# Low parts of weight blocks on GpSimd, and 24 modulation blocks summed by VectorE, in a two-layer block kernel

### Which function is being tuned?

```python
# first layer
u = rmsnorm(x) ; proj = u @ a_w_in                      # xb, gate: 2048 x 4096
r = sigmoid(xblk @ w_r + b_r); i = sigmoid(xblk @ w_i + b_i)   # gates
y = (scan(a, b) * silu(gate)) @ a_w_out                 # aout: 2048 x 2048
h = x + rmsnorm(y); h = h + sigmoid(h @ ple_w_gate) * (p @ ple_w_proj)
# second layer
mod   = silu(c)     @ w_mod + b_mod                     # 2048 x 12288, one vector
mod_c = silu(c_ctx) @ w_mod + b_mod                     # the first third is used
p_i, p_ff, p_fb, p_q, p_g, p_cv, p_cg, p_gc, p_gh = split(modulate(rmsnorm(x)) @ w_in)
y_h = (rmsnorm(hgrn_bidir(...)) * silu(p_g)) @ hgrn_out_w      # hout
y_c = silu(layer_norm(axial_dwconv(p_cv * sigmoid(p_cg)))) @ conv_pw_w   # pw
x = x + ga_m * rmsnorm((sigmoid(p_gc) * y_c + sigmoid(p_gh) * y_h) @ w_out)
x = x + ga_f * rmsnorm(square(relu(modulate(rmsnorm(x)) @ mlp_w1)) @ mlp_w2)
```

### Which lines change?

In the first layer (`a_in` but its first four tiles, `a_gates`, `a_out`) and in the stretch from q to hout (`w_in` tiles 24 to 39 and 56 to 71, `pw`, `hout`) every second weight block has its low part written by GpSimd and not by VectorE. The other low parts stay on VectorE. Column groups 1, 2 and 3 of the modulation, 24 blocks, become "v" blocks; group 0 and the second half of group 4 stay "p" blocks. The "v" blocks of the first layer are placed anew: one behind every second xb tile from the fourth, one behind every gate tile, one or two behind every aout tile. GpSimd now follows the common order of steps, so its sums of squares stand at their places in it. The two banks of "p" rows change places.

```diff
+SHARED = {"a_in": ((4, 32),), "a_gates": ((0, 4),), "a_out": ((0, 16),), "w_in": ((24, 40), (56, 72)), "pw": ((0, 16),), "hout": ((0, 16),)}
...
-    mods = [i for i in range(192) if i // 8 not in (0, 1, 2, 3, 4, 20)]
+    mods = [i for i in range(192) if i // 8 not in (0, 4, 20)]
...
-    spread = list(range(32)) + list(range(36, 40))
+    spread = list(range(8)) + list(range(36, 40))
...
             add("xb", "a_in", 2 * j + n)
-            if j > 2 and n:
-                add_spread()
+            add_mod(int(j > 2 and n), 64)
...
         add("gate", "a_in", 16 + j)
...
-        if j % 2:
-            add_spread()
-        add_mod(int(j % 2 or j == 14), 64)
+        add_mod(1, 64)
     for j in range(16):
         add("aout", "a_out", j)
         if j % 3 == 0:
             add_spread()
-        add_mod(1, 64)
+        add_mod(1 + int(j % 4 == 1), 64)
...
+        if b["of"] == "w":
+            shared = any(lo <= b["index"] < hi for lo, hi in SHARED.get(b["name"], ()))
+            b["low"] = "pool" if shared and b["n"] % 2 else "vector"
+            count[b["low"]] += 1
+            b["low_n"] = count[b["low"]]
...
     def row_bank(n):
-        return (6, 4)[n % 2]
+        return (4, 6)[n % 2]
...
             else:
-                w.wait_ge(w_lo, n + 1)
+                w.wait_ge(*low_done(n))
...
-            if what == "low":
+            if what == "low" and blocks[a[0]]["low"] == "vector":
                 low_part(*a)
...
     def pool_program(pool):
         w = Once(pool)
+        def low_part(i, k):
+            w.wait_ge(w_hi, k + 1)
+            pool.tensor_tensor(WL[:, k % NB, :], WF[:, i % NF, :], raw(WH[:, k % NB, :]), ALU.subtract).then_inc(w_lp, 1)
...
+        for what, *a in steps:
+            if what == "low" and blocks[a[0]]["low"] == "pool":
+                low_part(*a)
+            elif what == "evac" and a[0][0] == "aout":
+                add_square(0, a[0][1])
```

More of the change, by code:

```diff
@@ L177, in timetable @@
     assert not mods and not spread
-    count = {"w": 0, "v": 0, "p": 0}
+    count = {"w": 0, "v": 0, "p": 0, "vector": 0, "pool": 0}
     for b in blocks:
@@ L619, in build @@
     s_x = [sem(f"s_x{q}") for q in range(len(XPIECES))]
-    w_hi, w_lo, prod, mod_v, mod_p = (sem(n) for n in ("w_hi", "w_lo", "prod", "mod_v", "mod_p"))
+    w_hi, w_lo, w_lp, prod, mod_v, mod_p = (sem(n) for n in ("w_hi", "w_lo", "w_lp", "prod", "mod_v", "mod_p"))
     free = [sem(f"free{g}") for g in range(GBANKS)]
@@ L768, in sg_done, with low_done @@
         return sg_v, n + 1
+    weights = [b for b in blocks if b["of"] == "w"]
+    def low_done(k):
+        b = weights[k]
+        return (w_lp if b["low"] == "pool" else w_lo), b["low_n"]
     def freed(i):
         b = blocks[i]
-        return {"w": w_lo, "v": mod_v, "p": mod_p}[b["of"]], b["n"]
+        return low_done(b["n"] - 1) if b["of"] == "w" else ({"v": mod_v, "p": mod_p}[b["of"]], b["n"])
     def mod_blocks(cg):
@@ L2145, in pool_program, with add_square @@
         w = Once(pool)
-        pool.memset(ONES[:, :], 1.0).then_inc(ones_ok, 1)
-        for group in range(4):
-            if group == 3:
+        def low_part(i, k):
+            w.wait_ge(w_hi, k + 1)
+            pool.tensor_tensor(WL[:, k % NB, :], WF[:, i % NF, :], raw(WH[:, k % NB, :]), ALU.subtract).then_inc(w_lp, 1)
+        def add_square(group, ft):
+            if 0 < ft < 15:
+                w.wait_ge(sq, 16 * group + ft + 1)
+                w.wait_ge(acc, 14 * group + ft - 1)
+                pool.tensor_tensor(ACC, ACC, SQ[ft % 2], ALU.add).then_inc(acc, 1)
+        pool.memset(ONES[:, :], 1.0).then_inc(ones_ok, 1)
+        shares = [(at, width) for at, width, by in LAST if by == "p"]
+        for what, *a in steps:
[3 more added lines that the diff above has]
+                add_square(0, a[0][1])
+            elif what == "after" and a[0] == "pleg" and a[2] == 3:
+                add_square(1, a[1])
+            elif (what == "after" and a[0] == "wout" and a[2] == 2) and ("wout", a[1]) not in WHOLE:
+                add_square(2, a[1])
+            elif what == "add_y2" and a[0] == 0:
                 w.wait_ge(st_cp, 1)
@@ L2151, in pool_program @@
                 w.wait_ge(s_back, 16)
-                for n, (at, width) in enumerate((at, width) for at, width, by in LAST if by == "p"):
+                for n, (at, width) in enumerate(shares):
                     y = YO1[:, at:at + width, :]
@@ L2156, in pool_program @@
                     pool.tensor_tensor(XT2[:, at:at + width, :], XT2[:, at:at + width, :], y, ALU.add).then_inc(x3_p, 1)
[L2157 to L2167, removed]
+            elif what == "evac" and a[0][0] == "mlp2" and a[0][1][0] == 3:
+                add_square(3, a[0][1][1])
+            elif what == "finish":
+                w.wait_ge(y2_s, 1)
+                w.wait_ge(st_cp, 2)
+                for n, (at, width) in enumerate(shares):
+                    y = YO2[:, at:at + width, :]
+                    pool.tensor_tensor(y, y, rs_b(RSTD[0], width), ALU.mult).then_inc(p_own, 1)
+                    w.wait_ge(p_own, len(shares) + n + 1)
+                    pool.tensor_tensor(y, y, XT2[:, at:at + width, :], ALU.add).then_inc(out_p, 1)
     blk = ctx.enter_context(nc.Block())
```

### What does the profiler show before the change?

How to read it: one execution, slowest core, us unless ns; L and a number is a source line. 1 busy time by engine, 2 the same in 40 slices (tenths; PEclk the granted TensorE clock), 3 DMA queues, 4 the chain that set the end, 5 groups by cost and what they waited for, 6 DMA issues and landing times.

```text
span 2089.8 us, 31175 instructions
## 1 busy us (share of the span) xinstructions
PE 2052.2 (98%) x12480; PEld 1804.9 (86%) x12480; DVE 1568.9 (75%) x2370; ACT 1035.9 (50%) x1560; POOL 81.4 (4%) x73
## 2 busy tenths in 40 slices
PE   8999999999999999999999999999999999999997
PEld 8999999888888888998888888788888888888886
DVE  6889986779798686678879898576766756656665
ACT  6876445656423223545555555555445435434543
POOL 0000020110000000000000001200000000000012
PEclk9999999999999999999999999999999999999999
DMA  7778897667524666444438989555875766555552
GB/s 289 233 245 288 299 319 261 235 197 256 162 99 158 206 236 228 140 143 131 141 131 311 336 289 343 164 173 193 275 239 190 258 215 197 181 190 195 188 178 98
DMA packets 122690, 449.87 MB, mean 215 GB/s; under 512 B 13745, under 2 KB 14129, under 8 KB 122033
## 3 DMA queue, kind: packets, MB, share of 16 engines
q1 hardware_dynamic: 122544, 447.88, 63.2%
HBM read 443.63 MB, written 4.19 MB: 214 GB/s over the span
## 4 chain that ended last, share of the span: by engine, by line
PE 72%; DVE 2%; ACT 1%; issue 0%; POOL 0%; POOLq 0%; ACTq 0%; DVEq 0%
PE bank L859 72%; DVE WL L1558 0%; DVE AR L1565 0%; PE bank L1017 0%; DVE SR L1565 0%; ACT WH L1157 0%; DVE AR L1558 0%; ACT AR L1157 0%; ACT AR L1158 0%; ACT L1158 0%; POOL AR L2165 0%; PE bank L1048 0%; ACT SR L1158 0%; POOL AR L2167 0%; DVE AR L1661 0%
## 5 line engine op out<-in xcount | busy, mean ns | idle before, releaser
L859 PE MATMUL bank<-SR,WH 128*128 128x512 f32 (+1 forms) x6240 | 1715.1, 361 | 15.9 <-DVE WL L1558 7.6
L859 PE MATMUL bank<-SR,WL 128*128 128x256 f32 (+1 forms) x4960 | 1124.7, 285 | 1.6 <-DVE SR L1565 1.6
L859 PEld LDWEIGHTS bank<-SR,WL 128*128 128x128 f32 x4960 | 936.8, 189 | 168.5 <-DVE SR L1565 3.0
L859 PEld LDWEIGHTS bank<-SR,WH 128*128 128x128 f32 x6240 | 986.5, 190 | 64.6 <-issue 18.4
L1157 ACT ACTIVATE WH<-WF 128x1024 fp32r<-128x1024 f32 x636 | 671.5, 1057 | 483.7 <-PE bank L859 431.0
L1558 DVE TENSOR_TENSOR WL<-WF,WH 128x1024 fp32r<-128x1024 f32 x636 | 770.2, 1223 | 127.0 <-ACT WH L1157 123.1
L1157 ACT ACTIVATE AR<-bank 128x256 f32<-128x256 f32 (+1 forms) x262 | 107.1, 413 | 312.8 <-PE bank L859 309.5
L1565 DVE SCALAR_TENSOR_TENSOR AR<-WF,SM,AR 128x512 f32<-128x512 f32 (+1 forms) x210 | 208.2, 1017 | 4.6 <-DMA WF<-in_mod 0.2
L1558 DVE TENSOR_TENSOR AR<-AR 128x256 f32<-128x256 f32 (+3 forms) x366 | 149.3, 438 | 48.7 <-ACT AR L1158 33.2
L1558 DVE TENSOR_TENSOR AR<-bank,AR 128x256 f32<-128x256 f32 (+1 forms) x234 | 100.3, 431 | 99.0 <-ACT AR L1157 68.9
L2160 POOL TENSOR_TENSOR AR<-AR 128x256 f32<-128x256 f32 x56 | 68.1, 1216 | 1990.8 <-ACT AR L1158 1990.7
(11 more groups left out here) (90 smaller groups left out, 546.6 us busy)
## 6 DMA issues: line engine op xcount, KB each, us to landing
WF<-in_mlp SPq DMA_DIRECT2D x256, 512.0 KB, 4.0
WF<-in_mod SPq DMA_DIRECT2D x192, 512.0 KB, 5.1
WF<-in_w_in SPq DMA_DIRECT2D x176, 512.0 KB, 4.3
WF<-in_a_in SPq DMA_DIRECT2D x64, 512.0 KB, 5.2
WF<-in_a_out SPq DMA_DIRECT2D x32, 512.0 KB, 6.1
WF<-in_ple_g SPq DMA_DIRECT2D x32, 512.0 KB, 4.6
WF<-in_w_out SPq DMA_DIRECT2D x32, 512.0 KB, 5.9
WF<-in_pw SPq DMA_DIRECT2D x16, 512.0 KB, 3.4
```

Source lines behind the costliest of these rows:

```text
L859: return tensor.matmul(o, l, r, start=start, stop=stop, skip_group_check=True)
```

### How long did it take before?

| what | value |
|---|---|
| time, median of 3 (range) | 2089.68 us (2088.97 to 2091.5) |
| span of the profiled execution | 2089.8 us |
| TensorE matmul busy | 2052.2 us, 98% |
| TensorE weight load busy | 1804.9 us, 86% |
| VectorE busy | 1568.9 us, 75% |
| ScalarE busy | 1035.9 us, 50% |
| GpSimd busy | 81.4 us, 4% |
| share of the chain of waits that ended last on TensorE | 72% |
| weights and inputs read | 443.63 MB, 214 GB/s over the span |

### Did it help?

Slower: a run takes 4.1% more time than it did.

The changed kernel takes 2175.65 us (median; 2173.61 to 2177.27) where the kernel before takes 2090.43 us: ratio 1.0409, 95% interval 1.0396 to 1.0421. That is 85 us slower, far outside the forecast range.

What follows compares the result with a forecast made beforehand. TensorE was taken to set the end, VectorE its next limit; with VectorE's excess hiding TensorE's saving, 2089.7 + 11 us in the first layer + 0 from q to hout gave about 2100 us, range 2073 to 2130.

Steps and rivals of the forecast that it cites:

- TensorE loses 24 blocks, worth 11.5 us, and VectorE is its next limit: First layer, 60 to 340 us: 12 block pairs off TensorE save 13 us, three closings return 1.5; VectorE already busy 243.4 of 280.
- the strongest to the other side: Hindrance hidden in VectorE's waits for ScalarE and the weights' three-block lead; 11.5 us come through: 2078 us; faster by over 0.2%: 0.40.
- Moved work on VectorE is even, 240 us in the first layer's stretch: First layer: VectorE sums 17 more blocks, +51 us, and gives away about 44 low parts, -54 us, leaving 240 us.
- VectorE loses 0.6 us per us of GpSimd, 62 us for 44 low parts: First layer: 103 us of added GpSimd low parts hinder VectorE when both read two SBUF tensors, costing it about 62 us.
- Half of the excess is charged, +11 us: First layer: VectorE wants 302 us in 280; some work reads PSUM or falls into gaps, so half the excess counts.
- From q to hout VectorE gains and loses the same, 0 us: Stretch from q to hout: about 48 low parts' worth of VectorE work each way, so no time change.
- The forecast's own 302 us: VectorE's predicted need in the first layer's 280 us stretch: 240 us of its work plus 62 us lost to GpSimd.

### Why was the prediction wrong?

The main cause of the 85 us: while GpSimd subtracts 128x1024 from two tensors in SBUF, VectorE's operations with two inputs in SBUF stand still, and VectorE had no room for that. With the same order of work and GpSimd's low parts reported just as late, but with GpSimd filling a scratch tile with a constant where it reads (all but 8 columns of each low part left out), the kernel took 2084.4 us and VectorE was busy 1534.4 us; with the reads it takes 2175.65 us and VectorE is busy 1695.9 us. That is 161.5 us longer for 257.8 us of GpSimd's low parts, 1.7 us for each of the 96.

Two sums of squares on GpSimd serve as marks that both kernels have: the last one behind the first layer's output products (338.86 us before, 401.45 us after) and the first one behind hout (1268.39 and 1353.56 us). So 62.6 us are lost up to the first mark, 22.6 us from there to the second, and nothing behind it.

The forecast was +11 us, the result +85. Of the 74 us between them some 27 come from the size of the hindrance, some 24 from the charging of half the excess, and 23 from the stretch from q to hout, which stood at 0. Point by point:

- *TensorE loses 24 blocks, worth 11.5 us, and VectorE is its next limit.* Right in kind. With GpSimd's part cut to 8 columns the kernel was 8 us faster than before, 2083.3 us: that is the path named as the strongest to the other side, at 2083 and not 2078 us. (The row of a pair gives 1.06 us from 104.49 us on, and not 1.08 from 104.41; that changes the sum by 0.3 us.)
- *Moved work on VectorE is even, 240 us in the first layer's stretch.* Right: with fills in place of the reads it was busy 239.8 us from 60 us to the first mark.
- *VectorE loses 0.6 us per us of GpSimd, 62 us for 44 low parts.* That the two hinder each other was right, the size too small: from 60 us to the first mark VectorE was busy 329.3 us with the reads and 239.8 us with fills, so it lost 89.5 us beside 43 low parts, 2.1 us for each and not 1.4. The 0.6 came from one meeting, a GpSimd sum of 0.74 us that cost VectorE 0.45 us. VectorE's two subtractions beside it, one by one, in the kernel before:

```profile
264.45 1.21 DVE L1558 TENSOR_TENSOR WL<-WF,WH 128x1024 fp32r<-128x1024 f32 x1
...
265.74 1.61 DVE L1558 TENSOR_TENSOR WL<-WF,WH 128x1024 fp32r<-128x1024 f32 x1
```

  GpSimd's sum lasted from 264.47 to 266.27 us. It waited while the first subtraction ran, took its 0.74 us, and the second subtraction ended 1.08 us behind it. So VectorE lost all but some 0.3 us of GpSimd's operation, and not a share of it. An estimate from that: 2.34 us (the shortest low part) less 0.29 is 2.05 us each, 88 us for 43; measured 89.5. With the same low parts in pieces of 128x256 it would be 0.45 us for each of 173 pieces, 78 us; measured 312.1 - 239.8 = 72.3 us, and that kernel took 2151.9 us. The ratio doesn't carry over to an operation three times as long.
- *Half of the excess is charged, +11 us.* This step failed. VectorE's work doesn't shrink because it is too much, and some waits stay in a full engine. With only the 24 blocks moved and no low part on GpSimd, VectorE had 288.7 us of work in a stretch that was 278.9 us long before, and the stretch grew to 299.9: the whole excess of 9.8 us and 11 us of waits. In the changed kernel it is 329.3 us of work and 12.1 us of waits, 341.45 us. The forecast's own 302 us with 11 us of waits would have given +34 us, the measured 329 us gives +62; 62.6 us were lost there.
- *From q to hout VectorE gains and loses the same, 0 us.* Its busy time was nearly even there (671.2 of 819 us before, from 449.45 us to the second mark, and 687.1 of 840 us after, from 513 us), but the time was not: the second mark moved by 22.6 us more than the first. With only the low parts moved to GpSimd 20.7 us of it came, with only the modulation blocks moved none, and none with fills in place of the reads.

In that second stretch VectorE isn't full in the mean, but TensorE waits for single results of it and of ScalarE. TensorE's waits in the kernel before (740 to 1170 us), then in the changed one (800 to 1240 us); us in total, times, longest:

```profile
PE bank L859 <- issue: 2.8, 3, 1.7
PE bank L859 <- ACT AR L1157: 1.5, 2, 1.0
PE bank L859 <- DVE AR L1558: 0.3, 1, 0.3
```

```profile
PE bank L870 <- DVE WL L1569: 5.8, 3, 2.7
PE bank L870 <- ACT AR L1168: 5.5, 4, 2.7
PE bank L870 <- DVE AR L1569: 4.9, 6, 2.4
PE bank L870 <- issue: 2.1, 2, 1.5
PE bank L1059 <- DVE AR L1569: 1.3, 1, 1.3
```

That is 4.6 us before and 19.6 us after, 15 of the 22.6 us; where the other 7 or so arise was not followed up. The likely reading is that a VectorE operation held behind GpSimd delays the chain of engines that it stands in (TensorE waits up to 2.7 us at a time), whatever the mean load.

The two halves of the change don't add: 24 blocks to VectorE alone cost 21 us, the low parts to GpSimd alone 36 us, both 85 us. In the first layer it is 21.1 and 15.5 against 62.6 us. Alone, the low parts leave VectorE at 269.8 of 294.3 us from 60 us to the first mark, and the blocks leave it at 288.7 of 299.9 us; together nothing of either fits into its waits. With the low parts alone 15.5 us were lost in spite of 24.5 us of waits: the mean hides that VectorE was busy 59.6 of the 60 us from 180 to 240 us.

One part stays open in size. In the first layer the granted TensorE clock was 0.92 in the mean (1.00 before; with only the blocks moved 0.97): at times it fell from 2.4 to 1.2 GHz, each time close to a wait of TensorE. It waited 3.3 us until 87.1 us, for instance, and from 87.9 to 94.6 us the clock was 0.50. What that adds to the 62.6 us was not measured by itself, but it can't be the main part: VectorE was busy 329.3 of the 341.45 us and waited only the other 12.1 us, and of those 8.6 us were for ScalarE's rounded copies.

### What carries over to other kernels?

Before giving elementwise work to GpSimd, count VectorE's own two-input SBUF operations in that stretch: a low part moved away relieves VectorE by 1.22 us here and takes 1.7 us from it, 2.1 us where VectorE is full. If it must be shared, short instructions hurt less than long ones, and a full engine is to be charged the whole excess, not a part of it. Two moves that draw on the same slack are priced together, not one by one.

### What did the runs show of the hardware?

- The hold is by instruction, not a sharing of bandwidth: VectorE's 0.42 us operation ended 0.3 us behind GpSimd's, after 2.31 us, and all 24 sums of 128x512 that came up while a low part was running ended 0.55 us behind it. The Trainium skill has this in "SBUF — State Buffer", Who interferes with whom: the shared port pair is a lock, and the other side waits for the whole instruction. The traces agree with it (2.31 us for 0.42 us).
- GpSimd operations that only write did not hinder VectorE: 672 fills, 211.6 us, left its sums at 758 ns (750 to 754 before). The same section of the Trainium skill says that VectorE's two-input operations contend with GpSimd's reads and not with what only writes; this run agrees.
- VectorE operations with one input in PSUM kept their length beside GpSimd: 417 ns in the mean with the change, 419 ns before (`AR<-bank,AR`, 224 of them).
- GpSimd itself lost little with long instructions (2.69 us in the mean, 2.34 us the shortest) and much with short ones (1.04 us against 0.74 us).
